# A retrieval layer's gate tensor, half of it built by adding scatters instead of by TensorE tables

**Profile.** The page is one execution under the profiler, slowest core; times in us unless marked ns, Lnnn a source line. Parts: engine busy times, 40 slices in busy tenths (PEclk is TensorE's granted clock), DMA queues, the critical chain, the costliest instruction groups (busy, mean ns, idle before and its releaser), DMA issues.

```text
span 1909.7 us, 28641 instructions
## 1 busy us (share of the span) xinstructions
PE 1888.0 (99%) x10133; PEld 1585.4 (83%) x10133; DVE 1598.9 (84%) x3127; ACT 977.2 (51%) x2046; POOL 824.3 (43%) x590
## 2 busy tenths in 40 slices
PE   9999999999999999999999999999999999999999
PEld 9989989888887878888887788888888888788887
DVE  4877246867999999999888777799999989889998
ACT  5277053335888878888988752332222222222221
POOL 1445001010333333343465556355556666556564
PEclk9999999999999999999999999999999999999999
DMA  7110422235899999999999999899999999999996
GB/s 271 45 33 1 165 78 100 72 120 200 295 341 331 332 317 310 352 348 351 335 399 400 409 389 412 319 369 406 403 387 397 406 406 400 406 404 400 401 406 249
DMA packets 203514, 580.89 MB, mean 304 GB/s; under 512 B 19953, under 2 KB 57713, under 8 KB 201201
## 3 DMA queue, kind: packets, MB, share of 16 engines
q0 software_dynamic: 73728, 268.47, 37.4%
q1 hardware_dynamic: 61008, 182.18, 25.4%
q10 hardware_dynamic: 68640, 128.48, 17.9%
HBM read 504.60 MB, written 74.45 MB: 303 GB/s over the span
## 4 chain that ended last, share of the span: by engine, by line
PE 70%; DMA 14%; DVE 6%; issue 4%; ACT 3%; POOL 2%; ACTq 0%; DVEq 0%; POOLq 0%
PE ps L340 22%; PE ps L342 21%; PE ps L341 21%; DMA ring_a<-in_v,expert_ids 5%; DMA ring_b<-in_v,expert_ids 4%; DMA gel_dram<-arena_b 2%; DMA ring_c<-in_v,expert_ids 2%; DVE sparse L1223 2%; PE ps L1554 1%; DMA g_dram<-arena_a 1%; PE ps L1556 1%; PE ps L1515 1%; DVE v_lo_slots_b L1235 1%; DVE arena_a L1247 1%; POOL ring_c L853 1%
## 5 line engine op out<-in xcount | busy, mean ns | idle before, releaser
L340 PE MATMUL ps<-v_hi_slots,w_lo 128*128 128x512 f32 x1024 | 399.2, 390 | 2.3 <-DVE w_lo L1253 2.2
L342 PE MATMUL ps<-v_hi_slots,w_lo 128*128 128x512 f32 x1024 | 398.4, 389 | 0.0
L340 PE MATMUL ps<-feat_hi,w_hi 128*128 128x512 f32 (+1 forms) x936 | 361.3, 386 | 1.1 <-DVE w_lo L1126 0.7
L342 PE MATMUL ps<-feat_hi,w_lo 128*128 128x512 f32 (+1 forms) x936 | 352.0, 376 | 0.0
L341 PE MATMUL ps<-feat_lo,w_hi 128*128 128x512 f32 (+1 forms) x936 | 350.6, 375 | 0.0
L737 ACT ACTIVATE w_lo<-arena_a 128x512 fp32r<-128x512 f32 x128 | 81.0, 633 | 493.2 <-DVE arena_a L1247 334.1
L853 POOL DMA_INDIRECT ring_a<-in_u_rows,expert_ids x86 | 116.8, 1358 | 301.2 <-DVE ring_a L1215 166.3
L340 PEld LDWEIGHTS ps<-v_hi_slots,w_lo 128*128 128x128 f32 x1024 | 192.2, 188 | 44.9 <-DVE w_lo L1253 5.3
L342 PEld LDWEIGHTS ps<-v_hi_slots,w_lo 128*128 128x128 f32 x1024 | 192.2, 188 | 40.1
L342 PEld LDWEIGHTS ps<-feat_hi,w_lo 128*128 128x128 f32 x936 | 176.1, 188 | 33.5
L341 PEld LDWEIGHTS ps<-feat_lo,w_hi 128*128 128x128 f32 x936 | 176.7, 189 | 29.3
(11 more groups left out here) (230 smaller groups left out, 4405.8 us busy)
## 6 DMA issues: line engine op xcount, KB each, us to landing
arena_a<-in_v ACTq DMA_DIRECT2D x121, 512.0 KB, 7.6
w_raw<-in_uT SPq DMA_DIRECT2D x85, 512.0 KB
g_dram<-arena_a ACTq DMA_DIRECT2D x64, 512.0 KB, 9.9
gel_dram<-arena_b ACTq DMA_DIRECT2D x120, 256.0 KB, 5.6
w_raw<-gel_dram SPq DMA_DIRECT2D x120, 256.0 KB, 7.9
arena_a<-in_uT SPq DMA_DIRECT2D x43, 512.0 KB, 6.6
w_raw<-in_w_all SPq DMA_DIRECT2D x16, 1024.0 KB, 5.6
arena_b<-g_dram SPq DMA_DIRECT2D x32, 512.0 KB, 11.7
```

The source lines that it names most:

```text
L340: nc.tensor.matmul(out, lh, rh, start=first, stop=False)
L342: return nc.tensor.matmul(out, ll, rh, start=False, stop=last)
```

**Timings so far.**

| | before |
|---|---|
| time, median of 3 (lowest to highest) | 1906.67 us (1906.04 to 1908.48) |
| span of the profiled execution | 1909.7 us |
| PE busy | 1888.0 us (99%) |
| DVE busy | 1598.9 us (84%) |
| ACT busy | 977.2 us (51%) |
| POOL busy | 824.3 us (43%) |
| DMA packets, moved | 203514, 580.89 MB |
| hidden stage, first and last GELU | 426.8 and 1205.4 us |

**Task.**

```python
def peer_ffn(xn, wq, subkeys, u, v):
    b, n, d = xn.shape
    xt = xn.reshape(-1, PEER_CHUNK, d)
    sk = subkeys.astype(jnp.float32)

    def chunk_fn(xc):
        q = (xc @ wq).astype(jnp.float32).reshape(PEER_CHUNK, PEER_HEADS, 2, PEER_HALF)
        s = jnp.einsum('chpe,hpke->chpk', q, sk)
        sv, si = lax.top_k(s, PEER_TOPK)
        comb = (sv[:, :, 0, :, None] + sv[:, :, 1, None, :]).reshape(PEER_CHUNK, PEER_HEADS, PEER_TOPK * PEER_TOPK)
        cv, ci = lax.top_k(comb, PEER_TOPK)
        i1 = jnp.take_along_axis(si[:, :, 0], ci // PEER_TOPK, axis=-1)
        i2 = jnp.take_along_axis(si[:, :, 1], ci % PEER_TOPK, axis=-1)
        e = i1 * PEER_NKEYS + i2
        g = jax.nn.softmax(cv, axis=-1)
        hid = jnp.einsum('cd,chkd->chk', xc, u[e], preferred_element_type=jnp.float32)
        a = jax.nn.gelu(hid, approximate=False) * g
        out = jnp.einsum('chk,chkd->cd', a, v[e].astype(jnp.float32))
        return out.astype(xc.dtype)
...
def encoder_layer(x, norm1_g, w_in, ...):
    h = rms_norm(x, norm1_g)
    z = h @ w_in
    ...
    mix = jnp.concatenate([pool_mixer(...), gqa_attention(...)], axis=-1)
    x = x + mix @ w_out
    x = x + peer_ffn(rms_norm(x, norm2_g), peer_wq, peer_subkeys, peer_u, peer_v)
    return x
```

**Patch.** The gates of tiles 2 and 3 are built by TensorE as before (64 groups, spread over slabs 50 to 113). The gates of tiles 0 and 1 are added onto zeros in `g_dram` by 256 indirect DMAs of GpSimd, each of 128 single words, one for each token of the tile; after every 16 of them (one head) GpSimd waits until all earlier ones have landed, since two heads may have chosen the same expert. GpSimd issues them in between its gathers, three to a slab from slab 4 on. Sixteen DMAs of ScalarE's queue store the zeros while `z` is computed. VectorE computes the addresses. The pace of the dots is 1.5 to a slab up to slab 48, 1.3 up to slab 81 and 3 from there (before: 1.75 up to slab 81, then 2.6 and 2.8).

```diff
-NG_DEN = NDEN // SG
+SCAT = (0, 1)
+TAB = (2, 3)
+NGT = len(TAB) * P // SG
+NBT = len(TAB) * P // BLK
 def group_slab(g):
 
-    return 8 + g * 105 // NG_DEN
+    return 50 + g * 36 // 32 if g < 32 else 87 + (g - 32) * 27 // 32
 def dots_by(e):
 
-    return min(7 * max(min(e - 6, 75), 0) // 4 + 13 * max(min(e - 81, 32), 0) // 5 + 14 * max(e - 113, 0) // 5, 243)
+    return min(3 * max(min(e - 6, 42), 0) // 2 + 13 * max(min(e - 48, 33), 0) // 10 + 3 * max(e - 81, 0), 246)
+
+
+def scatters_by(e):
+
+    return min(2 * P, 3 * max(e - 3, 0))
...
@@ the zeros are stored by ScalarE's queue while z is computed @@
             for c in range(N_WIN):
                 z_out(c)
+                if c == 0:
+                    act.wait_ge(zero_v, 2)
+                if c < 4:
+                    for i in range(4 * c, 4 * c + 4):
+                        act.dma_start(g_dram[i, :, 0:NBLK - NBT, :],
+                                      KV_[:, 2 * TOK:2 * TOK + (NBLK - NBT) * CH * BLK].bitcast(F32).rearrange(
+                                          "p (b x) -> p b x", b=NBLK - NBT)).then_inc(blank_out, 16)
...
             act.wait_ge(zero_v, 2)
+            act.wait_ge(blank_out, 16 * 16)
             nc.scalar.activation(Vh2, z[:, :, V_COL:V_COL + P].rearrange("p t (a b) -> p t a b", a=2),
                                  ACT.Copy).then_inc(v_parts, 1)
...
@@ GpSimd @@
             before_v = dots_by(NK - 1)
-            for n in range(before_v + 2):
-                gather(n)
-            sent = before_v + 2
+            g_words = g_dram.rearrange("c p b x -> (c p b x)").unsqueeze(1)
+
+            def scatter(k):
+                t, j = k // P, k % P
+                if j == 0:
+                    pool.wait_ge(blank_out, 16 * 16)
+                    pool.wait_ge(scat_ok[t], 1)
+                elif j % TOPK == 0:
+                    pool.wait_ge(scat_out[t], 16 * j)
+                nc.gpsimd.indirect_dma_start(
+                    out=g_words, out_offset=bass.IndirectOffsetOnAxis(ap=scat_idx[:, t, j:j + 1], axis=0),
+                    in_=B_[:, 3136 + k:3137 + k], in_offset=None, compute_op=ALU.add).then_inc(scat_out[t], 16)
+
+            sent, put = 0, 0
+            for e in range(NK):
+                goal, end = scatters_by(e), dots_by(e) + 3
+                while put < goal or sent < min(end, before_v + 2):
+                    if sent < min(end, before_v + 2):
+                        gather(sent)
+                        sent += 1
+                    if put < goal:
+                        scatter(put)
+                        put += 1
...
@@ VectorE: where in the gate tensor each gate of tiles 0 and 1 belongs @@
+            def scatter_ids(t, quad):
+                word = scat_idx[:, t, 64 * quad:64 * quad + 64]
+                steps.settle()
+                steps.did(ts(word, keys_u[0], 0x78, 16, ALU.bitwise_and, ALU.logical_shift_left))
+                steps.step(ts(keys_u[1], keys_u[1], 0x7F, 12, ALU.bitwise_and, ALU.logical_shift_left))
+                steps.did(tt(word, word, keys_u[1], ALU.bitwise_or))
+                steps.step(ts(keys_u[0], keys_u[0], 7, 5, ALU.bitwise_and, ALU.logical_shift_left))
+                steps.step(tt(word, word, keys_u[0], ALU.bitwise_or))
+                steps.did(tt(word, word, place_u[:, t:t + 1].to_broadcast([P, 64]), ALU.bitwise_or))
...
@@ SyncE: the first gate loads of the output stage @@
-                if e in (92, 97, 102):
-                    piece = (e - 92) // 5
-                    sp.wait_ge(par_ev, DT)
+                if e in (97, 102, 107):
+                    piece = {97: 2, 102: 0, 107: 1}[e]
+                    sp.wait_ge(par_ev, len(TAB))
                     sp.wait_ge(gts_ok, 2)
-                    for i in range(2):
-                        sp.wait_ge(g_out[i], 16 * 4 * 2 * (piece + 1))
+                    if piece < len(SCAT):
+                        sp.wait_ge(scat_out[piece], 16 * P)
+                    else:
+                        for i in range(2):
+                            sp.wait_ge(g_out[i], 16 * 4 * 2 * (piece - len(SCAT) + 1))
                     load_gates(0, piece)
...
@@ TensorE: transposes of a tile's keys and gates, and the tables' count @@
-                    if k == (7 if e == flip_slab[0] else 5):
-                        for t in range(DT):
+                    if k == 5:
+                        for i, t in enumerate(TAB):
                             if flip_slab[t] == e:
-                                flip_params(t)
+                                flip_params(i)
...
-            pe.wait_ge(g_ev, NG_DEN)
-            pe.wait_ge(par_ev, DT)
+            pe.wait_ge(g_ev, NGT)
+            pe.wait_ge(par_ev, len(TAB))
```

More of the change, by code:

```diff
@@ L192, in build @@
         table_word, exp_word = st[:, 264:265], st[:, 265:266]
+        place_of = st[:, 266:266 + len(SCAT)]
         ssum8, srec8 = st[:, 248:256], st[:, 256:264]
@@ L233, in build @@
         t_u, place = iu2[:, 320:384], iu2[:, 384:384 + TOPK]
+        place_u, keys_u = iu2[:, 400:400 + len(SCAT)], (t_u, iu2[:, 404:468])
+        scat_idx = view(B_[:, 2880:3136].bitcast(U32), 0, 2, P)
+        scat_gate = view(B_, 3136, 2, HEADS, TOPK)
         vr = view(A_, 0, 4, D)
@@ L289, in build @@
         dve_step, zero_v, zero_k = sem("dve_step"), sem("zero_v"), sem("zero_k")
+        blank_out, scat_ids = sem("blank_out"), sem("scat_ids")
+        scat_ok = [sem(f"scat_ok{t}") for t in SCAT]
+        scat_out = [sem(f"scat_out{t}") for t in SCAT]
         y_tiles = (4, 5, 0, 1, 2, 3)
@@ L297, in build, with gates_of @@
         softmax_step[0] = softmax_step[4] = -1
-        flip_slab = {t: softmax_step[t] + 4 if t else 5 for t in range(DT)}
+        flip_slab = {t: softmax_step[t] + 4 for t in TAB}
         def groups_in(e):
-            return [g for g in range(NG_DEN) if group_slab(g) == e]
+            return [g for g in range(NGT) if group_slab(g) == e]
         def parts_in(e):
             return [q for q in range(PARTS) if topk_slab(q) == e]
+        def gates_of(t):
+            return gts[:, t - DT, :, :] if t >= DT else scat_gate[:, t, :, :] if t in SCAT else CE
         def score_unit(q):
@@ L315, in build @@
                   (poolw[:, :], io["pool_w"]), (gqk, io["gqk"].partition_broadcast(P)),
-                  (B_[:, 5376:5760], io["rope"])]
+                  (B_[:, 5376:5760], io["rope"]), (place_of, io["place"])]
         s_dram, gel_dram, g_dram, y_dram = io["s_dram"], io["gel_dram"], io["g_dram"], io["y_dram"]
@@ L434, in load_gates @@
                              ).then_inc(G_in[c % 2], 16)
-            v_first = group_slab(8 * NBLK - 9) + 6
+            v_first = group_slab(8 * NBT - 9) + 6
             for e in range(NK):
@@ L444, in _ @@
                     if e == v_first:
-                        sp.wait_ge(g_out[0], 16 * 4 * (NBLK // 2))
+                        sp.wait_ge(g_out[0], 16 * 4 * (NBT // 2))
                     load_v(e - v_first)
-                if e in (92, 97, 102):
-                    piece = (e - 92) // 5
-                    sp.wait_ge(par_ev, DT)
+                if e in (97, 102, 107):
+                    piece = {97: 2, 102: 0, 107: 1}[e]
+                    sp.wait_ge(par_ev, len(TAB))
                     sp.wait_ge(gts_ok, 2)
-                    for i in range(2):
-                        sp.wait_ge(g_out[i], 16 * 4 * 2 * (piece + 1))
+                    if piece < len(SCAT):
[3 more added lines that the diff above has]
+                            sp.wait_ge(g_out[i], 16 * 4 * 2 * (piece - len(SCAT) + 1))
                     load_gates(0, piece)
                 if e == v_first + 9:
-                    sp.wait_ge(g_out[1], 16 * 4 * (NBLK // 2))
+                    sp.wait_ge(g_out[1], 16 * 4 * (NBT // 2))
                     load_gates(0, 3)
@@ L727, in exp_of @@
                 act.wait_ge(ce_ok, softmax_tiles.index(t) + 1)
-                e = gts[:, t - DT, :, :] if t >= DT else CE
+                e = gates_of(t)
                 nc.scalar.activation(e, e, ACT.Exp).then_inc(ce_exp, 1)
@@ L741, in store_g @@
                 act.wait_ge(g_ev, 8 * b + 8)
-                act.dma_start(g_dram[c0:c0 + 4, :, b, :].rearrange("c p x -> p c x"),
+                act.dma_start(g_dram[c0:c0 + 4, :, NBLK - NBT + b, :].rearrange("c p x -> p c x"),
                               Gst[:, b % 2, CH * c0:CH * (c0 + 4), :].rearrange("p (c e) t -> p c (e t)", c=4)
@@ L753, in _ @@
                 elif e == NK - CH:
-                    act.wait_ge(g_mm, NG_DEN)
+                    act.wait_ge(g_mm, NGT)
                 elif NK - 4 <= e < NK - 1:
@@ L763, in _ @@
                     act.dma_start(gel_dram[e], gel[:, e % 3, :]).then_inc(gel_out[e % 3], 16)
-                for b in range(NBLK):
+                for b in range(NBT):
                     if 0 <= e - group_slab(8 * b + 7) - 1 < 4:
@@ L775, in _ @@
                     if e == 124:
-                        act.wait_ge(g_out[1], 64 * (NBLK // 2))
```

(34 more changed lines are left out.)

**Forecast.** The prediction took TensorE to bound the hidden stage before, and GpSimd to set the pace of slabs 4 to 88 after: 16 blocks, each 3.5 us longer, 1907 + 56, about 1962 us. It predicted 1960 us, 1864 to 2050.

**After the run.** Run time went up by 12.6%.

| | before | after |
|---|---|---|
| time, median (lowest to highest) | 1906.37 us (1906.04 to 1908.48), 4 runs | 2147.88 us (2144.57 to 2150.61), 4 runs |
| ratio, 95% interval | | 1.1262 (1.1246 to 1.1278) |
| span of the profiled execution | 1909.7 us | 2148.8 us |
| PE busy | 1888.0 us (99%) | 1936.0 us (90%) |
| POOL busy | 824.3 us (43%) | 1256.4 us (58%) |

A forecast was written before the change was run, and what follows sets the result against it.

The forecast's parts named there:

- the right mechanism: Slabs 4 to 88: GpSimd falls behind, VectorE waits at a dot, low part of `u` comes late, TensorE stalls; +56 us.
- Taking away 64 groups of tables saves 34 us: Slabs 8 to 50: 64 groups at 0.53 us go, 34 us, plus about 1 us of transposes; slab 6.1 to 5.5 us.
- A scatter costs GpSimd the 1.3 us, start to start, of a gather with as many descriptors: On GpSimd: a scatter also writes 128 descriptors, so it was put at a gather's 1.3 us from start to start.
- The forecast's other case: Single-word scatters cost GpSimd well under 1 us and land fast; 35 us of tables saved, 1872 us; faster given 0.36.
- A gather takes 1.3 us from start to start: On GpSimd: a gather takes 0.94 to 1.98 us, the next starts about 0.3 us later; 1.3 us used.
- GpSimd waits 4 to 6 us for landing after every 16 scatters: End of each block: wait for the last scatter, 4 to 6 us; gathers land 4.1 us after issue at best, 10 at median.
- A block of 16 scatters, with the gathers between them, takes GpSimd 36 us: Per 5.3 slabs: 24 x 1.3 = 31 us plus landing wait, about 36 us, against 32.5 us before.
- Three dots to a slab late add a few us: Late slabs: the pace of three dots a slab adds perhaps a few us where the DMA rings are full.
- the forecast's own sum: Slabs 4 to 88: 16 blocks, each 3.5 us longer than before, +56 us on 1907, about 1962 us.

**Why the prediction was wrong.**

The forecast named the right mechanism and the right sign, and was far too small: 1960 us, at most 2050, against 2147.88. The term that failed is the price of one scatter on GpSimd.

The main cause is GpSimd's time. With the scatters left out the changed kernel takes 1894.2 us in place of 2147.9; with memsets of the same length on GpSimd in their place, and no DMA, it takes 2123.4; with as many words sent by SyncE's queue and none by GpSimd, 1893.3. GpSimd runs one program in order, so a gather behind three scatters comes late, VectorE stands at the dot that needs it, and TensorE waits for the low part of `u` that VectorE makes behind the dot.

- *Taking away 64 groups of tables saves 34 us.* The saving was there, and a little larger: without scatters the changed kernel is 40 us ahead of the one before at the GELU of slab 84, tables, transposes and waits for one-hots together. 20 us of it are lost again later.
- *A scatter costs GpSimd the 1.3 us, start to start, of a gather with as many descriptors.* This is the step that failed. The price was carried over from gathers, which add nothing; a scatter that adds took 2.06 us. Written without the addition, a scatter took 1.27 us from start to start at best, as assumed, and 1.52 at the mean; with it, 1.86 at best and 2.06 at the mean. The changed kernel with plain writes took 2026.1 us, 122 us less. The forecast's other case made a scatter cheaper than a gather; a dearer one was not priced.
- *A gather takes 1.3 us from start to start.* That was taken from the faster half of the rows: the median of the row that it cites is 1.18 us, 1.48 with the gap. Measured after, the mean is 1.57 us (1.27 + 0.30).
- *GpSimd waits 4 to 6 us for landing after every 16 scatters.* Too much: 32.3 us in all, 2.0 a block.
- *A block of 16 scatters, with the gathers between them, takes GpSimd 36 us.* With 96 dots in the 66 slabs from 18 to 84 it has 7.8 gathers, and by the measured terms takes 16 x 2.06 + 7.8 x 1.57 + 2.0 = 47.2 us. Over 5.33 slabs that is 8.9 us a slab; the timeline shows 8.65 there, where the kernel before needs 6.25. This stretch is 159 us of the loss. Of the 11 us that the forecast lacked in a block, the scatters' price is 12 (16 x 0.76) and the gathers' 2, less about 3 for the wait. With 47.2 us a block the forecast's own sum gives 1907 + 16 x (47.2 - 32.5) = 2142 us; that it comes so near is in part luck, as it spreads evenly what fell unevenly: nothing was lost up to slab 18, and 22 us behind slab 96.
- *Three dots to a slab late add a few us.* Wrong where scatters are still to come: from slab 84 to 96 the kernel loses 61 us, and GpSimd issues gathers and scatters by turns there, with one wait for landing of 3.5 us and else none above 0.31 us between them, until the last scatter at 1197 us. From slab 96 to 127 even the kernel without scatters loses 10 us against the one before; whether by the dots was not tried.

The Trainium skill, "Perfetto Trace Analysis", section "DMA Instruction — SWDGE (GPSIMD)", says that the end which the profiler reports for a DMA issued from GpSimd is the moment when the last DSP finishes generating descriptors, not when the data has moved. The trace agrees: in the changed kernel a gather into `ring_a` takes GpSimd 1.00 us at the median, and gathers land 10.3 us after issue. The Trainium skill, "DMA: Bandwidth & Descriptors", section "SWDGE vs HWDGE vs iDMA", has per-element accumulation in DMAs issued from GpSimd alone. By that, this work can't be handed to SyncE as the plain words were; no run here tried it.

**What to carry to other kernels.**

Price a GpSimd DMA by GpSimd's time from start to start, at the mean and not at the least of the rows, and measure the very form first: an adding scatter of 128 words cost 2.06 us where a gather of 128 rows cost 1.57. Then add up what one slab asks of that engine. Below a slab's time it was nearly free (128 scatters at 1.5 to a slab cost 25 us, 16 of them where gathers came at three to a slab), above it the excess came back as slab time (the same 128 at three to a slab cost 123 us), since whatever stands behind it in the program is late. Here the sum is short: at 1.45 gathers to a slab GpSimd spends 2.3 us on them, which leaves 4 of the 6.25 us that a slab took before, and three adding scatters want 6.2. GpSimd's mean share of 43% busy in the kernel before does not show this.

**What was not expected of the hardware.**

The addition costs on the issuing side: an indirect DMA that scatters 128 words took GpSimd at least 0.97 us when it wrote them and 1.55 us when it added them, and GpSimd's queue carried 8,192 more packets for 256 plain scatters and 36,864 more for 256 adding ones.

TensorE's granted clock fell in the stage that GpSimd held up with the adding scatters. The window from 550 to 900 us of the kernel after (columns as in its first line):

```profile
core 0: us, PE busy (x) PEld busy (x) DVE busy (x) ACT busy (x) POOL busy (x), PEclk, DMA share, GB/s
550.00:900.00 350.00, 267.58 (x1044) 210.61 (x1043) 218.98 (x669) 98.20 (x183) 285.76 (x181) 0.86 0.69 190
```

and matmuls behind one of the waits in it:

```profile
612.13 0.80 PE L358 MATMUL ps<-feat_hi,w_hi 128*128 128x512 f32 x1 [2.69 <-DVE w_lo L1185]
612.73 0.63 PE L359 MATMUL ps<-feat_lo,w_hi 128*128 128x512 f32 x1
613.15 0.63 PE L360 MATMUL ps<-feat_hi,w_lo 128*128 128x512 f32 x1
```

Behind a wait of 2.69 us the matmuls start every 0.42 us in place of 0.23, at the lower of the clock's two levels, 1.2 in place of 2.4 GHz (the granted clock is 0.50 from 612 to 614 us); the mean of the longer window is 0.86. It goes with the stalls: without the scatters the window from 550 to 900 us has 1.00 and no idle time. Nor does it set the pace: GpSimd is busy 285.8 us of these 350 with 181 instructions, and their gaps of 0.30 us fill 54 of the other 64 (181 x 0.30), so it is GpSimd that has no time to spare there. No run changed the clock alone.
